# Token tiles loaded in turned layout, with 1/rms spread over partitions by a small matmul

## The chip, the cores and the metric

The kernel runs on the 8 cores of one Trainium2 chip. Each core computes the output of its own 128 tokens; nothing is exchanged between cores. The metric is the device time in microseconds (us) of the slowest core.

## The reference

A block of a diffusion backbone: 1024 latent tokens of width 1024 and 256 context tokens. Cut to what matters:

```python
h_x = rms_norm(x, gain1) * (1 + sc1) + sh1          # sc1, sh1, ... = silu(c) @ w_ada + b_ada
h_c = rms_norm(ctx, gain1) * (1 + csc1) + csh1
u, q, k, v, g, ga, gb = split(h_x @ w_in)
y_four = fft2(u over positions and channels).real @ four_w_out
# bidirectional retention: sums of decayed k^T v over all other tokens and the context
o = retention(rope(q), rope(k), v, state from h_c @ w_in[k, v])
y_ret = (silu(g) * group_norm(o)) @ ret_w_out
x = x + g1 * ((sigmoid(ga) * y_four + sigmoid(gb) * y_ret) @ w_out)
x = x + g2 * (relu(h2 @ w_mlp1) ** 2 @ w_mlp2)      # h2 = modulated rms_norm of the new x
out = rms_norm(x, final_gain)
```

All data are fp32. Each fp32 product is built from a high and a low part of both factors, in three matmuls.

## The kernel before, in words

Each core goes through the whole token mixer for keys and values: ten tiles of 128 tokens, in the order seven other latent tiles (0 to 6), two context tiles (7 and 8) and the core's own tile (9, `OWN`). Engines run from programs of their own; every order and every wait is written out by hand with semaphores. What is on an engine's list runs in the order of that list, and each queue issues its transfers in order.

**Front part.** x (eight 512 KB tiles, `x_all`) comes in first, then the position table and eight 1 MB blocks of `w_ada`. ScalarE computes the root of the mean square of each latent tile (`token_root`), VectorE its reciprocal (`token_rstd`, counted by `rstd_done`). TensorE does the position transform (`dft`) and the modulation rows (`ada`). VectorE makes `sh1` and `a1` from those (`mod_done`), then turns the transform sums into `ch_raw` (`sum_of`), and TensorE makes the `u` product.

**Tile loop.** For tile i: VectorE multiplies the token rows with 1/rms (`normalize`, line 684, into one buffer `xh`); TensorE transposes `xh` in eight 128x128 matmuls into two PSUM banks (`turn`, line 1038); ScalarE applies scale and shift by channel from PSUM (`modulate`, line 451, into one buffer `h_raw`) and copies the high part (line 455); VectorE makes the low part (`split_h`, line 664). TensorE multiplies with the k and v weights (`product`, lines 1023 to 1025), and then adds the decayed k^T v of the tile before (`kv`, line 1119). VectorE rotates the keys (`keys`), weights the values (`values`, line 723), and between these adds blocks of the second modulation product, `ada2` (line 738): 32 blocks of 512 KB, spread over the ten iterations, whose loads the POOL queue issues into two buffers, each as soon as its block has been used (`ada2_free`).

Three things set the order around the change:

- VectorE's iteration i starts with `token_rstd` of a context tile (for i = 5 and 6 alone), then `normalize(i + 2)` and `split_h(i + 1)`; it ends with `values(i)`, which waits for the v product of tile i.
- TensorE's iteration i starts with `turn(i + 1)`; then k, v, `kv(i - 1)`.
- SP's queue loads the weight chunks in the order of `STREAM`. The chunks `v` go where `x_all` lay, so they wait for `normalize(1)`, and the chunks and tiles behind them wait in the queue too. The chunks from `g` 1 on go where the k and v weights lie, and wait for the last k product.

After the loop come the own products q, g, ga, gb, the retention of the own tile, the two output products, and the MLP. The x of the own tile stays in `xs[OWN % 2]` and is read by the first residual (`x1`).

Of the kernel before, what the change touches and what calls it, by code (L numbers as in the profile page):

```python
# [19 lines left out]
ALU = mybir.AluOpType  # L20
# [88 lines left out]
def program(nc, ins, out):  # L109
    with ExitStack() as ctx:  # L110
# [46 lines left out]
        xs = [place(f"xs{n}", o_x + 4 * KB * n, [P, D]) for n in range(2)]  # L157
        x1 = xs[OWN % 2]
        xh = place("xh", o_x + 8 * KB, [P, D])
        kT = place("kT", o_x + 8 * KB, [P, PAIRS, P])  # L160
        qT = place("qT", o_x + 10 * KB, [P, PAIRS, P])
        yp_hi = place("yp_hi", o_x + 12 * KB, [P, GROUPS, P], F32R)
        yp_lo = place("yp_lo", o_x + 14 * KB, [P, GROUPS, P], F32R)
        dmask = place("dmask", o_x + 12 * KB, [P, HEADS, P])

        o_h = 152 * KB
# [36 lines left out]
        def small(name, shape, dt=F32):  # L203
# [47 lines left out]
        w_in = [sem(f"w_in{s}") for s in range(SLOTS)]  # L251
        xs_in = [sem("xs_in0"), sem("xs_in1")]
        bias2_in = sem("bias2_in")
        ada2_in = [sem("ada2_in0"), sem("ada2_in1")]
# [18 lines left out]

        xhat_done, xT_done, hraw_done, hhi_done, hlo_done = (sem("xhat_done"), sem("xT_done"), sem("hraw_done"),
                                                             sem("hhi_done"), sem("hlo_done"))
# [27 lines left out]
        def two_banks(b):  # L303
            return ps[:, b:b + 2, :].rearrange("p b c -> p (b c)")

        def split_rest(engine, c, done, rows=slice(0, 4)):
# [13 lines left out]
        def _(sp):  # L320
# [17 lines left out]
            def load_tile(i):  # L338
                if i >= 4:

                    sp.wait_ge(xhat_done, i - 1)
                src = ins["x"][i] if i < OTHERS else ins["x"][NT - 1] if i == OWN else ins["ctx"][i - OTHERS]
                sp.dma_start(xs[i % 2][:], src).then_inc(xs_in[i % 2], 16)

# [32 lines left out]
            load_chunk(("g", 0))  # L377
            for i in range(6, TILES):
                load_tile(i)
            for c in STREAM[INDEX[("g", 1)]:]:  # L380
                load_chunk(c)
                if c == ("ga", 3):

                    sp.wait_ge(q_done, 1)
                    sp.dma_start(gn_b[:], ins["gn"].to_broadcast([P, RW])).then_inc(gn_in, 16)
                if c == ("w1", 4):

                    sp.wait_ge(y_done, 2)
                    sp.dma_start(fgain_b[:], ins["final_gain"].to_broadcast([P, D])).then_inc(fgain_in, 16)
# [29 lines left out]
        def _(act):  # L419
# [18 lines left out]
            def modulate(i):  # L438

                r = 1 if OTHERS <= i < OWN else 0  # L440
                act.wait_ge(xT_done, i + 1)
                if i == 0:
                    act.wait_ge(mod_done, 1)
                else:
                    act.wait_ge(hlo_done, i)
                if i >= 2:
                    act.wait_ge(v_mm, i - 1)
                else:
                    act.wait_ge(dft_done, NT)
                for k in range(KT):  # L450
                    ins_ = A(h_raw[:, k, :], ps[:, T_BANK + k // 4, (k % 4) * P:(k % 4 + 1) * P], ACT.Identity,  # L451
                             bias=sh1[:, k, r:r + 1], scale=a1[:, k, r:r + 1])
                ins_.then_inc(hraw_done, 1)
                act.wait_ge(hraw_done, i + 1)
                A(h_hi[i % 2][:], h_raw[:], ACT.Copy).then_inc(hhi_done, 1)  # L455

            def token_root(s):
                do.chain(A(junk[:], x_all[:, s, :] if s < NT else xs[(s - 1) % 2][:], ACT.Square, scale=D ** -0.5,
                           accum_out=ms[:, s:s + 1]))
                A(root[:, s:s + 1], ms[:, s:s + 1], ACT.Sqrt, bias=eps_t[:]).then_inc(root_done, 1)  # L460
# [53 lines left out]
            for i in range(TILES):  # L514
                if OTHERS <= i + 2 < OWN:
                    s = NT + i + 2 - OTHERS
                    act.wait_ge(xs_in[i % 2], 16 * (i // 2 + 1))
                    token_root(s)
                if 1 <= i < OWN:
# [129 lines left out]
        def _(dve):  # L649
# [25 lines left out]
            def normalize(i):  # L675

                col = i if i < OTHERS else NT - 1 if i == OWN else NT + i - OTHERS
# [5 lines left out]
                src = xs[i % 2][:] if i >= 2 else x_all[:, i, :]  # L683
                V.tensor_scalar(xh[:], src, rstd[:, col:col + 1], None, ALU.mult).then_inc(xhat_done, 1)

# [86 lines left out]
            do.chain(V.tensor_tensor(lg[:], lg[:], lw[:, 4, :], ALU.subtract))  # L772
            normalize(0)

# [15 lines left out]


            dve.wait_ge(dft_done, NT)
            dve.wait_ge(zero_in, 16)
# [45 lines left out]
            for i in range(TILES):  # L839
# [15 lines left out]
                if i == 7:  # L855

                    dve.wait_ge(yf_done, 2)
                    do.chain(V.tensor_tensor(dmask[:], dist[:, 0, :][:, None, :].to_broadcast([P, HEADS, P]),
                                             lg[:].rearrange("p (h z) -> p h z", z=2)[:, :, 0:1].to_broadcast([P, HEADS, P]),
# [152 lines left out]
        def _(pe):  # L1012
# [379 lines left out]
```

## Time and profile before

| | |
|---|---|
| median of 3 runs | 405.66 us (404.62 to 406.07) |
| the profiled execution | 405.64 us |
| its span on the slowest core (core 6) | 403.7 us |
| spans of the eight cores | 387.1 to 403.7 us |
| busy on core 6: PE, DVE, ACT, POOL | 350.3, 291.9, 215.7, 76.8 us |

PE is TensorE, DVE VectorE, ACT ScalarE, SP and POOL the queues that issue loads. The profile is of one execution; its time is 1.94 us above its longest span. PE is busy 87% of the span, but stages with different limits are added up in that: from 306 to 397 us (the MLP) PE is busy without a gap, in the 230 us that carry the change it is not.

### The profile page before, as it was taken

The numbers are of one execution on the slowest core, as the hardware profiler recorded it, in microseconds if no ns is written. First come the engines' busy times: TensorE is split into PE (matmuls) and PEld (weight loads), VectorE is DVE, ScalarE is ACT, GpSimd is POOL, SyncE is SP. The second block draws the span as 40 slices with busy tenths as digits, with TensorE's granted clock in tenths as the row PEclk, the third lists the DMA queues.
The fourth block names the chain that finished last, engine by engine and source line by source line (L and its number), as shares of the span: only waits on it lengthen the run. The fifth ranks groups of instructions, "written<-read, shape, count | busy, mean of one in ns | idle before, by whom it ended". The sixth has DMA issues, their size and how long they took to land.

```text
span 403.7 us, 4651 instructions; the slowest of 8 cores (387.1 to 403.7 us)
## 1 busy us (share of the span) xinstructions
PE 350.3 (87%) x1856; PEld 285.4 (71%) x1856; DVE 291.9 (72%) x287; ACT 215.7 (53%) x270; POOL 76.8 (19%) x50
## 2 busy tenths in 40 slices
PE   0899649989999999999989599578919999999993
PEld 0897229868878888888768478456817888888882
DVE  1784078549574798888752977977988499978594
ACT  4853047792404654534105646394435698777652
POOL 0000031541111111111117126433960000000000
PEclk9999768999999999999999799978968999999998
DMA  6999972995768546433479298906774999999901
GB/s 198 336 331 345 338 272 65 303 325 187 222 215 308 204 165 181 160 118 104 169 242 346 98 338 328 382 14 206 260 312 161 332 334 343 342 337 337 399 23 52
DMA packets 18773, 98.17 MB, mean 243 GB/s; under 512 B 2224, under 2 KB 3392, under 8 KB 10304
## 3 DMA queue, kind: packets, MB, share of 16 engines
q1 hardware_dynamic: 13680, 80.71, 57.6%
q0 software_dynamic: 4640, 16.80, 12.6%
q10 hardware_dynamic: 432, 0.37, 0.3%
q8 instruction: 15, 0.25, 0.2%
q14 instruction: 6, 0.05, 0.1%
HBM read 97.34 MB, written 0.52 MB: 242 GB/s over the span
## 4 chain that ended last, share of the span: by engine, by line
PE 28%; DVE 15%; DMA 9%; issue 3%; ACT 2%; DVEq 0%
PE ps L1023 8%; PE ps L1024 8%; PE ps L1025 8%; DMA ada_w<-in_ada 6%; DVE w_lo L309 3%; DMA w_raw<-in_w_stream 2%; DVE xs L946 2%; PE ps L1038 2%; DVE ada_acc L738 2%; ACT w_hi L429 1%; PE ps L1201 1%; DVE o_ret L910 1%; DVE y_sum L932 1%; DVE h_lo L664 1%; DVE vcat L723 1%
## 5 line engine op out<-in xcount | busy, mean ns | idle before, releaser
L429 ACT ACTIVATE w_hi<-w_raw 128x2048 fp32r<-128x2048 f32 x56 | 105.6, 1910 | 48.2 <-DMA w_raw<-in_w_stream 48.1
L309 DVE TENSOR_TENSOR w_lo<-w_raw,w_hi 128x2048 fp32r<-128x2048 f32 (+1 forms) x48 | 112.6, 2372 | 15.4 <-ACT w_hi L429 15.3
L1023 PE MATMUL ps<-w_hi,h_hi 128*128 128x512 f32 x288 | 115.4, 401 | 0.0
L1024 PE MATMUL ps<-w_lo,h_hi 128*128 128x512 f32 x288 | 113.3, 394 | 0.0
L1025 PE MATMUL ps<-w_hi,h_lo 128*128 128x512 f32 x288 | 113.1, 393 | 0.0
L309 POOL TENSOR_TENSOR w_lo<-w_raw,w_hi 128x2048 fp32r<-128x2048 f32 (+1 forms) x12 | 55.6, 4639 | 113.7 <-ACT w_hi L436 57.0
L738 DVE SCALAR_TENSOR_TENSOR ada_acc<-ada_w,silu_c,ada_acc 128x1024 f32<-128x1024 f32 x32 | 44.3, 1398 | 35.5 <-DMA ada_w<-in_ada 35.2
L1023 PEld LDWEIGHTS ps<-w_hi,h_hi 128*128 128x128 f32 x288 | 54.9, 191 | 12.2 <-DVE h_lo L664 0.6
L1025 PEld LDWEIGHTS ps<-w_hi,h_lo 128*128 128x128 f32 x288 | 54.8, 190 | 11.8
L1024 PEld LDWEIGHTS ps<-w_lo,h_hi 128*128 128x128 f32 x288 | 54.8, 190 | 11.1 <-issue 0.2
L451 ACT ACTIVATE h_raw<-ps,sh,a 128x128 f32<-128x128 f32 x80 | 29.0, 469 | 59.5 <-PE ps L1038 59.3
L414 POOL DMA_DIRECT2D ada_w<-in_ada x32 | 16.9, 529 | 107.8 <-DVE ada_acc L738 107.8
L1023 PE MATMUL ps<-tab_hi,x_hi 128*128 128x256 f32 x64 | 19.2, 300 | 12.0 <-DVE tab_lo L672 12.0
L1023 PE MATMUL ps<-w_hi,ffT_hi 128*128 128x512 f32 x64 | 25.6, 400 | 0.0
L1025 PE MATMUL ps<-w_hi,ffT_lo 128*128 128x512 f32 x64 | 25.0, 391 | 0.0
L1024 PE MATMUL ps<-w_lo,ffT_hi 128*128 128x512 f32 x64 | 24.9, 390 | 0.0
L1023 PEld LDWEIGHTS ps<-tab_hi,x_hi 128*128 128x128 f32 x64 | 12.9, 202 | 14.5 <-issue 14.5
L1038 PE MATMUL ps<-params,xh 128*128 128x128 f32 x88 | 13.6, 304 | 9.7 <-DVE xh L965 8.5
L1038 PEld LDWEIGHTS ps<-params,xh 128*128 128x128 f32 x88 | 11.1, 156 | 13.1 <-DVE xh L965 8.6
L1024 PE MATMUL ps<-tab_lo,x_hi 128*128 128x256 f32 x64 | 18.8, 293 | 0.0
L1025 PE MATMUL ps<-tab_hi,x_lo 128*128 128x256 f32 x64 | 18.7, 292 | 0.0
L664 DVE TENSOR_TENSOR h_lo<-h_raw,h_hi 128x1024 fp32r<-128x1024 f32 (+1 forms) x12 | 13.6, 1131 | 2.4 <-ACT h_hi L455 1.2
(179 smaller groups left out, 447.1 us busy)
## 6 DMA issues: line engine op xcount, KB each, us to landing
w_raw<-in_w_stream SPq DMA_DIRECT2D x58, 1024.0 KB, 9.6
ada_w<-in_ada POOLq DMA_DIRECT2D x32, 512.0 KB, 4.4
ada_w<-in_ada SPq DMA_DIRECT2D x8, 1024.0 KB, 23.0
x_all<-in_x SPq DMA_DIRECT2D x8, 512.0 KB, 10.3
xs<-in_x SPq DMA_DIRECT2D x6, 512.0 KB, 9.5
dft_raw<-in_dft SPq DMA_DIRECT2D x8, 128.0 KB, 9.7
xs<-in_ctx SPq DMA_DIRECT2D x2, 512.0 KB, 4.7
rope<-in_rope SPq DMA_DIRECT2D x1, 512.0 KB, 11.2
```

The lines of the kernel that those rows point to most:

```text
L309: engine.tensor_tensor(w_lo[s][:, rows, :], w_raw[s][:, rows, :], w_hi[s][:, rows, :].bitcast(F32), ALU.subtract).then_inc(done, 1)
L414: pool.dma_start(ada2_w[n % 2][:], ins["ada2"][n]).then_inc(ada2_in[n % 2], 16)
L429: A(w_hi[s][:], w_raw[s][:], ACT.Copy).then_inc(whi, 1)
L451: ins_ = A(h_raw[:, k, :], ps[:, T_BANK + k // 4, (k % 4) * P:(k % 4 + 1) * P], ACT.Identity, bias=sh1[:, k, r:r + 1], scale=a1[:, k, r:r ...
L664: return V.tensor_tensor(dst, src, hi.bitcast(F32), ALU.subtract)
L723: V.tensor_tensor(vcat[i % 2][:], src[:, :, None, :].to_broadcast([P, HEADS, 2, HD]), w[:, :, :, None].to_broadcast([P, HEADS, 2, HD]), AL ...
L738: ins_ = V.scalar_tensor_tensor(ada2_acc[:, q, :], ada2_w[n % 2][:], silu_c[:, k, 0:1], ada2_acc[:, q, :], ALU.mult, ALU.add)
L946: V.tensor_tensor(x1[:, cols], x1[:, cols], xh[:, cols], ALU.add).then_inc(done, 1)
L1023: M(dst, lhsT=l_hi, rhs=r_hi, start=first, stop=False, skip_group_check=shared)
L1024: M(dst, lhsT=l_hi, rhs=r_lo, start=False, stop=False, skip_group_check=shared)
L1025: return M(dst, lhsT=l_lo, rhs=r_hi, start=False, stop=last, skip_group_check=shared)
L1038: tr = nc.tensor.transpose(ps[:, bank, n * P:(n + 1) * P], src[:, t * P:(t + 1) * P], ident)
```

## The change

The host lays the ten tiles down a second time, turned: partition p holds channel k * 128 + p of every token, for k = 0 to 7 (`xt`). The loop loads these, and the eight transposes of each tile go. In the turned layout 1/rms belongs to a column, not to a partition. So one matmul per tile (`spread`, with a column of `rstd` repeated as the stationary operand and the identity as the moving one) writes 1/rms of the 128 tokens into all partitions of a PSUM strip of 128 columns, and `normalize` multiplies the turned tile with that strip. `modulate` then reads SBUF in place of PSUM. The eight latent strips are made together behind the last `ada`; the two context strips in TensorE's iterations 5 and 6. The context rows are still loaded as they were for their mean square, into a buffer of their own, and the own tile's rows once more for the residual. The core of the diff:

```diff
+        xhT = place("xhT", o_x + 8 * KB, [P, KT, P])
+        ctx_rows = place("ctx_rows", o_x + 12 * KB, [P, D])
             def load_tile(i):
-                if i >= 4:
+                if i >= 2:
                     sp.wait_ge(xhat_done, i - 1)
-                src = ins["x"][i] if i < OTHERS else ins["x"][NT - 1] if i == OWN else ins["ctx"][i - OTHERS]
-                sp.dma_start(xs[i % 2][:], src).then_inc(xs_in[i % 2], 16)
+                sp.dma_start(xs[i % 2][:], ins["xt"][i]).then_inc(xs_in[i % 2], 16)
+            def load_ctx(r):
+                sp.wait_ge(used, DONE[("fo", 1)])
+                if r:
+                    sp.wait_ge(root_done, NT + 1)
+                sp.dma_start(ctx_rows[:], ins["ctx"][r]).then_inc(ctx_in, 16)
             load_chunk(("u", 1))
+            load_tile(0)
+            load_tile(1)
             load_chunk(("k", 0))
                 sp.wait_ge(root_done, 4 * (n + 1))
-                sp.wait_ge(xhat_done, 2)
                 load_chunk(("v", n))
             load_chunk(("g", 0))
-            for i in range(6, TILES):
+            load_ctx(0)
+            load_tile(6)
+            load_ctx(1)
+            for i in range(7, TILES):
                 load_tile(i)
+            sp.wait_ge(xhat_done, TILES - 1)
+            sp.dma_start(x1[:], ins["x"][NT - 1]).then_inc(x1_in, 16)
             def modulate(i):
-                act.wait_ge(xT_done, i + 1)
+                act.wait_ge(xhat_done, i + 1)
-                    ins_ = A(h_raw[:, k, :], ps[:, T_BANK + k // 4, (k % 4) * P:(k % 4 + 1) * P], ACT.Identity,
+                    ins_ = A(h_raw[:, k, :], xhT[:, k, :], ACT.Identity,
             def normalize(i):
-                if i >= 2:
-                    dve.wait_ge(xs_in[i % 2], 16 * (i // 2))
-                dve.wait_ge(rstd_done, col + 1)
+                dve.wait_ge(xs_in[i % 2], 16 * (i // 2 + 1))
+                dve.wait_ge(rb_done, i - OTHERS + 2 if OTHERS <= i < OWN else 1)
                 if i:
-                    dve.wait_ge(xT_done, i)
-                V.tensor_scalar(xh[:], src, rstd[:, col:col + 1], None, ALU.mult).then_inc(xhat_done, 1)
+                    dve.wait_ge(hraw_done, i)
+                V.tensor_tensor(xhT[:], xs[i % 2][:].rearrange("p (k t) -> p k t", k=KT),
+                                dve_rows[:, None, :].to_broadcast([P, KT, P]), ALU.mult).then_inc(xhat_done, 1)
             do.chain(V.tensor_tensor(lg[:], lg[:], lw[:, 4, :], ALU.subtract))
-            normalize(0)
             dve.wait_ge(mod_done, 1)
+            normalize(0)
             dve.wait_ge(dft_done, NT)
-            def turn(i):
-                pe.wait_ge(xhat_done, i + 1)
-                if i:
-                    pe.wait_ge(hraw_done, i)
-                transposes(T_BANK, xh, range(4))
-                transposes(T_BANK + 1, xh, range(4, 8)).then_inc(xT_done, 1)
+            def spread(i):
+                return M(rows_of(i), lhsT=rstd[:, col:col + 1].to_broadcast([P, P]), rhs=ident, start=True, stop=True,
+                         skip_group_check=True)
-                if k == KT - 2:
-                    turn(0)
+            pe.wait_ge(rstd_done, NT)
+            for i in [*range(OTHERS), OWN]:
+                mm = spread(i)
+            mm.then_inc(rb_done, 1)
             for i in range(TILES):
-                if 1 <= i < OWN:
-                    turn(i + 1)
+                if OTHERS <= i + 2 < OWN:
+                    pe.wait_ge(rstd_done, NT + i + 2 - OTHERS + 1)
+                    pe.wait_ge(xhat_done, i + 3 - OTHERS)
+                    spread(i + 2).then_inc(rb_done, 1)
                     if i == 0 and kind == "k":
-                        turn(1)
                         channel_transform()
```

## Rows read from the trace of the kernel before

**Rows 1.** Spans and clocks of the cores.

```profile
core 1: 389.0 us, clock 0.965
core 3: 401.9 us, clock 0.950
core 6: 403.7 us, clock 0.946
```

**Rows 2.** Chain that ended last, 200 to 225 us: start, us, what.

```profile
208.63 10.73 DMA ada_w<-in_ada
```

**Rows 3.** Timeline, PE, core 6: start, us, line, count, [idle before, releaser].

```profile
146.96 1.09 PE L1038 MATMUL ps<-params,xh 128*128 128x128 f32 x8
159.92 1.09 PE L1038 MATMUL ps<-params,xh 128*128 128x128 f32 x8
198.16 1.09 PE L1119 MATMUL ps<-vcat,kr 128*64 128x128 f32 x16 [0.27 <-DVE vcat L723]
226.48 0.85 PE L1038 MATMUL ps<-params,kr 128*128 128x128 f32 x4 [2.58 <-DVE kr L705]
229.19 1.11 PE L1038 MATMUL ps<-params,kr 128*128 128x128 f32 x4 [1.86 <-DVE kr L705]
```

**Rows 4.** Timeline, DVE, core 6, tile loop.

```profile
102.49 1.28 DVE L738 SCALAR_TENSOR_TENSOR ada_acc<-ada_w,silu_c,ada_acc 128x1024 f32<-128x1024 f32 x1 [0.53 <-DMA ada_w<-in_ada]
156.56 1.22 DVE L723 TENSOR_TENSOR vcat<-ps,wdec 128x1024 f32<-128x1024 f32 x1
157.69 0.15 DVE L668 RECIPROCAL rstd<-root 128x1 f32<-128x1 f32 x1
219.45 4.98 DVE L738 SCALAR_TENSOR_TENSOR ada_acc<-ada_w,silu_c,ada_acc 128x1024 f32<-128x1024 f32 x1 [7.90 <-DMA ada_w<-in_ada]
```

**Rows 5.** Timeline, DVE, core 6, before the loop.

```profile
54.06 2.00 DVE L787 TENSOR_SCALAR a<-a 128x16 f32<-128x16 f32 x1
65.91 0.75 DVE L684 TENSOR_SCALAR xh<-x_all,rstd 128x1024 f32<-128x1024 f32 x1
79.44 2.73 DVE L309 TENSOR_TENSOR w_lo<-w_raw,w_hi 128x2048 fp32r<-128x2048 f32 x1 [3.46 <-ACT w_hi L429]
87.29 0.75 DVE L684 TENSOR_SCALAR xh<-xs,rstd 128x1024 f32<-128x1024 f32 x1 [5.12 <-DMA xs<-in_x]
```

**Rows 6.** Timeline, ACT, core 6.

```profile
57.29 0.63 ACT L491 ACTIVATE ch_hi<-ch_raw 128x512 fp32r<-128x512 f32 x1 [2.73 <-DVE ch_raw L799]
66.03 2.89 ACT L451 ACTIVATE h_raw<-ps,sh,a 128x128 f32<-128x128 f32 x8
109.21 0.58 ACT L527 ACTIVATE yf<-ps 128x512 f32<-128x512 f32 x1
```

**Rows 7.** Timeline, PE, core 6, the transposes of tile 0.

```profile
48.43 1.97 PE L1038 MATMUL ps<-params,xh 128*128 128x128 f32 x8
```

**Rows 8.** Timeline, POOL, core 6: its splits of weights.

```profile
53.68 2.34 POOL L309 TENSOR_TENSOR w_lo<-w_raw,w_hi 128x1024 fp32r<-128x1024 f32 x1 [53.23 <-ACT w_hi L436]
214.16 9.19 POOL L309 TENSOR_TENSOR w_lo<-w_raw,w_hi 128x2048 fp32r<-128x2048 f32 x2 [5.00 <-ACT w_hi L429]
```

**Rows 9.** Busy time by stretch, core 6: PE, PEld, DVE, ACT, POOL, PEclk, DMA, GB/s.

```profile
58.86:63.20 4.34, 4.34 (x21) 4.34 (x22) 4.30 (x5) 2.44 (x3) 2.37 (x1) 0.53 0.19 79
63.20:72.00 8.80, 8.80 (x75) 8.80 (x75) 7.00 (x9) 8.28 (x13) 0.00 (x0) 1.00 0.36 119
```

**Rows 10.** Waits of the SP queue, core 6: us in total, times, longest.

```profile
SPq L364 <- DVE xh L684: 27.0, 1, 27.0
```

**Rows 11.** Timeline, PE, core 1.

```profile
190.66 1.09 PE L1119 MATMUL ps<-vcat,kr 128*64 128x128 f32 x16
214.82 0.38 PE L1038 MATMUL ps<-params,kr 128*128 128x128 f32 x2
```

**Rows 12.** Timeline, DVE, core 1.

```profile
210.97 4.12 DVE L705 TENSOR_TENSOR kr<-rot_a,rot_b 128x512 f32<-128x512 f32 x1
```

**Rows 13.** Timeline, DVE, core 3.

```profile
158.73 0.15 DVE L668 RECIPROCAL rstd<-root 128x1 f32<-128x1 f32 x1
```

More of the change, by code:

```diff
@@ L157, in program @@
         xs = [place(f"xs{n}", o_x + 4 * KB * n, [P, D]) for n in range(2)]
-        x1 = xs[OWN % 2]
+        x1 = xs[1 - OWN % 2]
         xh = place("xh", o_x + 8 * KB, [P, D])
+        xhT = place("xhT", o_x + 8 * KB, [P, KT, P])
         kT = place("kT", o_x + 8 * KB, [P, PAIRS, P])
@@ L252, in program @@
         xs_in = [sem("xs_in0"), sem("xs_in1")]
+        x1_in, ctx_in = sem("x1_in"), sem("ctx_in")
         bias2_in = sem("bias2_in")
@@ L272, in program @@
         yf_done = sem("yf_done")
-        xhat_done, xT_done, hraw_done, hhi_done, hlo_done = (sem("xhat_done"), sem("xT_done"), sem("hraw_done"),
+        xhat_done, rb_done, hraw_done, hhi_done, hlo_done = (sem("xhat_done"), sem("rb_done"), sem("hraw_done"),
                                                              sem("hhi_done"), sem("hlo_done"))
@@ L304, in two_banks, with rows_of @@
             return ps[:, b:b + 2, :].rearrange("p b c -> p (b c)")
+        def rows_of(i):
+            n = i if i < OTHERS else OTHERS if i == OWN else i - OTHERS
+            return ps[:, T_BANK + n // 4, (n % 4) * P:(n % 4 + 1) * P]
         def split_rest(engine, c, done, rows=slice(0, 4)):
@@ L457, in token_root @@
             def token_root(s):
-                do.chain(A(junk[:], x_all[:, s, :] if s < NT else xs[(s - 1) % 2][:], ACT.Square, scale=D ** -0.5,
+                do.chain(A(junk[:], x_all[:, s, :] if s < NT else ctx_rows[:], ACT.Square, scale=D ** -0.5,
                            accum_out=ms[:, s:s + 1]))
@@ L515, in _ @@
                 if OTHERS <= i + 2 < OWN:
-                    s = NT + i + 2 - OTHERS
-                    act.wait_ge(xs_in[i % 2], 16 * (i // 2 + 1))
-                    token_root(s)
+                    r = i + 2 - OTHERS
+                    act.wait_ge(ctx_in, 16 * (r + 1))
+                    token_root(NT + r)
                 if 1 <= i < OWN:
@@ L675, in normalize @@
             def normalize(i):
-                col = i if i < OTHERS else NT - 1 if i == OWN else NT + i - OTHERS
-                if i >= 2:
-                    dve.wait_ge(xs_in[i % 2], 16 * (i // 2))
-                dve.wait_ge(rstd_done, col + 1)
+                dve.wait_ge(xs_in[i % 2], 16 * (i // 2 + 1))
+                dve.wait_ge(rb_done, i - OTHERS + 2 if OTHERS <= i < OWN else 1)
                 if i:
-                    dve.wait_ge(xT_done, i)
-                src = xs[i % 2][:] if i >= 2 else x_all[:, i, :]
-                V.tensor_scalar(xh[:], src, rstd[:, col:col + 1], None, ALU.mult).then_inc(xhat_done, 1)
+                    dve.wait_ge(hraw_done, i)
+                dve_rows = rows_of(i)
+                V.tensor_tensor(xhT[:], xs[i % 2][:].rearrange("p (k t) -> p k t", k=KT),
+                                dve_rows[:, None, :].to_broadcast([P, KT, P]), ALU.mult).then_inc(xhat_done, 1)
             def split_h(i):
@@ L857, in _ @@
                     dve.wait_ge(yf_done, 2)
+                    dve.wait_ge(root_done, TILES)
                     do.chain(V.tensor_tensor(dmask[:], dist[:, 0, :][:, None, :].to_broadcast([P, HEADS, P]),
@@ L944, in residual @@
                     dve.wait_ge(used, DONE[chunks[half]])
+                    if done is x1_done and half == 0:
+                        dve.wait_ge(x1_in, 16)
                     do.chain(V.tensor_tensor(xh[:, cols], ps[:, half, :], gate[:, cols], ALU.mult))
@@ L1057, in ada @@
                 mm.then_inc(ada_done, 1)
-            def turn(i):
-                pe.wait_ge(xhat_done, i + 1)
-                if i:
-                    pe.wait_ge(hraw_done, i)
-                transposes(T_BANK, xh, range(4))
-                transposes(T_BANK + 1, xh, range(4, 8)).then_inc(xT_done, 1)
+            def spread(i):
+                col = i if i < OTHERS else NT - 1 if i == OWN else NT + i - OTHERS
+                return M(rows_of(i), lhsT=rstd[:, col:col + 1].to_broadcast([P, P]), rhs=ident, start=True, stop=True,
+                         skip_group_check=True)
             pe.wait_ge(params_in, 16)
@@ L1318, in layouts, with turned @@
     }
+def turned(tiles):
+    n = tiles.shape[0]
+    return np.ascontiguousarray(tiles.reshape(n, P, KT, P).transpose(0, 3, 2, 1).reshape(n, P, D))
 def tile_order(core):
@@ L1385 @@
     for core in range(CORES):
-        own = {"x": np.ascontiguousarray(x[tile_order(core)]), **constants(core)}
+        mine = np.ascontiguousarray(x[tile_order(core)])
+        own = {"x": mine, "xt": np.concatenate([turned(mine[:OTHERS]), turned(shared["ctx"]), turned(mine[OTHERS:])]),
+               **constants(core)}
         maps.append({f"in_{k}": v for k, v in {**shared, **own}.items()})
```

## The prediction

> **What bounds the kernel now.** I read the spans of the cores first [rows 1], then the chain that ended last [rows 2], then PE, DVE, ACT and POOL in order of time over the 230 us that the change touches. The reader is to see two things.
>
> First, the chain does not run through PE in the tile loop, but through DVE and the loads of the ada2 blocks that DVE adds: the last block alone waits 10.73 us for its load [rows 2]. DVE is therefore almost a whole tile behind PE. TensorE's iteration 5 begins with the transposes at 146.96 [rows 3] and its k product starts at 148.05; DVE begins its own iteration 5 at 157.69, right after the values of tile 4 [rows 4]. PE's period there is 159.92 - 146.96 = 12.96 us, without idle time [rows 3]. So PE and DVE are both nearly full, and PE runs 9.6 us ahead.
>
> Second, that lead is partly lost behind the loop. PE starts the k product of tile 9 on core 6 at 198.16 + 1.03 = 199.2, and later waits 2.58 and 1.86 us for rotated keys [rows 3], because the last ada2 block came late and then stood 4.98 us instead of 1.28 [rows 4] while POOL split two weight chunks [rows 8]. After such pauses PE also runs for a while at half clock. From 199.2 to the end core 6 takes 403.7 - 199.2 = 204.5 us. Core 1 has no such wait: from 190.66 + 1.03 = 191.7 [rows 11] to 389.0 [rows 1] it takes 197.3 us. So a core whose PE is the late one needs 197.3 us from the k product of tile 9, even though its rotation of q also stands behind POOL (4.12 us) [rows 12]. What core 6 needs beyond that, 7.2 us, is slack that a later PE can eat.
>
> **The change, part by part.**
>
> *Front.* The transposes of tile 0 (1.97 us for eight at half clock [rows 7]) leave the gap before the last ada product; eight spread matmuls of the same shape come behind it, at about the same price. They are covered: `a1` is not finished by PE, but by a tiny DVE operation that stands from 54.06 to 56.06 [rows 5], until POOL's split that began at 53.68 ends [rows 8]. PE's part may come up to 2 us later at no cost; if POOL's split were earlier, up to 1.97 us would show. I take 0.
>
> `normalize` becomes a product of two tensors, one in PSUM. Its nearest row is `vcat` with the same shapes, 1.22 us [rows 4], against 0.75 [rows 5]: +0.47 each. `normalize(0)` moves from a time when DVE idles to just ahead of the first `sum_of`, and its tile comes behind the u chunks: 1.22 us and up to about 1 us of waiting, I take 1.75 in all. PE's u product starts that much later.
>
> `normalize(1)` now needs the single turned buffer free, so it waits until ScalarE has read tile 0. Before, it ran at 65.91 [rows 5], and ScalarE's `modulate(0)` ran 66.03 to 68.92 [rows 6]. With both 1.75 later, and 0.24 for the SBUF source (below), DVE stands from 67.7 to 70.9, and the k weights' low parts stand behind it. `normalize(1)` ends at 72.1, 5.4 us later than before.
>
> Against this, the v chunks, rope, fo and the tiles behind them no longer wait 27.0 us in the SP queue for `normalize(1)` [rows 10]. Two DVE waits go: 3.46 us for v 1 and 5.12 us for tile 2 [rows 5]. From 66.6 to 87.3 DVE had 20.7 us, 12.1 without these two; 72.1 + 12.1 = 84.2 for `normalize(2)`, against 87.29. With the longer `normalize` iteration 1 begins 2.7 us earlier (bounds: 5 earlier if more waits go, 1 later if the loads are no earlier).
>
> *Loop.* Transposes go from PE: 1.03 us for each of the eight tiles 2 to 9. They are worth nothing by themselves where DVE is the late one. DVE's four iterations 1 to 4 each grow by 0.47; in the first it is covered by a 0.53 us wait for a block [rows 4], so 1.4 us stay. DVE's iteration 5 starts at 157.69 - 2.7 + 1.4 = 156.4 on core 6, and by the same shift at 157.4 on core 3 (158.73 [rows 13]).
>
> `modulate` reads SBUF. Rows of 512 columns give 0.63 us from SBUF and 0.58 from PSUM [rows 6]: 0.03 to 0.05 for each of eight, 0.24 to 0.4 us for a tile, beside PE's work. The Trainium skill, VectorE: DVE Perf Modes, section on the TRN2 errata, has ScalarE paying 52 cycles more for an SBUF source than for PSUM; an estimate from that is 0.35 us for a tile, and the end would come out alike.
>
> *The added wait.* PE's iteration 5 now starts with a wait for `rstd` of the first context tile. DVE writes this as the first thing of its own iteration 5. So PE's lead is forbidden there: all PE's work, k and v of tile 5 first, is queued behind an operation that came 9.6 us after PE's start. The same wait stands in iteration 6. Call DVE's start of iteration 5 t:
>
> - `rstd` 0.15, one spread matmul, semaphores: 0.7 us (bounds 0.3, from 1.09 / 8 and a handover, and 1.2). k starts at t + 0.7.
> - PE has then idled some 12 us: without the transposes of tiles 2 to 5 it is there at 144 to 145. After an idle 5.1 us the granted clock was 0.53, the 1.2 GHz level, for 4.34 us, and then 1.00, 2.4 GHz [rows 9]; that loses 2.2 us (bounds 0 and 3).
> - k and v of a tile take 12.96 - 1.03 (turn) - 1.03 (kv) = 10.9 us: v ends at t + 13.8.
> - `values(5)` waits for v and takes 1.15: DVE's iteration 6 starts at t + 15.0, and PE's, with its wait, k at t + 15.7.
> - Iterations 6, 7 and 8 take PE 12.96 - 1.03 = 11.93 each, with no wait: k of tile 9 at t + 15.7 + 35.8 = t + 51.5. DVE is ahead of that: its iteration 8 began with the end of the values that PE awaited at 198.2 [rows 3], 40.5 after t; three longer `normalize` and two waits for ScalarE's reading (some 3 us in all) make it t + 45, and the low part that k of tile 9 needs is its first step.
>
> On core 6 that is 207.9, against 199.2: 8.7 us late, though each tile is a transpose shorter. PE is then the late one, as on core 1, so 197.3 us follow. The sum: core 6 ends at 156.4 + 51.5 + 197.3 = 405.2, core 3 at 406.2. With the 1.94 us around the span the slower gives 408.1; I forecast **408.0 us**, 0.6% over the median of 405.66 (the profiled 405.64 stands for it).
>
> *Extra loads.* Turned tiles 0 and 1, the two context tiles and own x: five times 512 KB more on the SP queue, about 2.6 MB. None is awaited by PE; the two context loads stand between loads of the loop. I put them at 0, with the price under the rivals.
>
> **The rivals.**
>
> *Faster: the early loads win back more than the wait takes.* The place is the start of DVE's iteration 5. By the sum a core's span is t + 248.8, so today's 403.7 is met at t = 154.9: that is the point from which it decides, 3.8 us ahead of today's t on core 3 and 2.8 on core 6, where I count 1.3. For it: from 27 us on the SP queue runs ahead, and DVE's waits for blocks beside loads in iterations 1 to 3 could shrink. Against: each block's load is issued only after its buffer was used, whatever SP did before; q 1, g 0 and their tiles still go out at the same events. With t at 151.5: 151.5 + 248.8 + 1.94 = 402.2 us.
>
> *Much slower: loads collide.* If each context load lies ahead of one ada2 block, the block waits about 1.5 us more: in the 10.73 us of the chain's load [rows 2] the block and the three chunks issued beside it came in, 3.5 MB, seven times 512 KB. That is 3 us by iteration 5; and if PE falls to half clock again at tile 6, 2.2 more: 408.0 + 5.2 = 413.2 us. The Trainium skill, DMA: Bandwidth & Descriptors, Issuing engines are not separate DMA queues, says that transfers of all issuing engines share the same 16 engines and interleave. No row isolates this price for a block.
>
> *The transposes were the bound.* If PE set the pace of the loop and the wait found `rstd` ready, eight times 1.03 would go: 397.4 us. Against: 157.69 [rows 4] stands 9.6 us behind 148.05 [rows 3].
>
> **How the numbers follow.** The forecast's mechanism has 0.58, with its own range 404.5 to 411.5; the collision 0.18, the faster rival 0.18, the transposes 0.06. A change within 0.5% (403.6 to 407.7 us) is about what a measurement of this kernel can't tell from none. Of the forecast's 0.58 some 0.26 lies inside and 0.32 above; of the faster rival 0.12 is below and 0.06 inside. Sum: faster 0.18, same 0.32, slower 0.50. The range 402.5 to 413.0 leaves out the last rival, and a part of the two ends.
>
> **What would show it.** In the profile after, PE should idle 10 to 13 us ahead of iteration 5, released by DVE `rstd` (line 668), with half clock behind it; k of tile 9 should start 6 to 10 us later on the slow cores; the waits for rotated keys should shrink or go; DVE should wait for ACT's `h_raw` ahead of `normalize(1)`; SP's 27 us wait should be gone, and the fast cores should lose more than the slow ones. I am wrong if PE finds `rstd` ready in iteration 5, or if iteration 5 of DVE starts before 153.

## The result, and the profile after

The changed kernel takes 413.54 us (median of ten runs) where the kernel before, on the same chip, took 405.58. In many runs, three of these ten among them, some or all cores of a die were granted a lower clock than the others: the ratio of 1.019 (413.10 us for the other seven; 95% interval 1.0163 to 1.0217) leaves those three out, and the table below takes of every run only the dies (four cores each) whose cores were all granted 0.925 or more. The forecast was 408.0 with a range of 402.5 to 413.0: the sign was right, the size was 5.5 us short, and the result lies just outside the range.

Spans of the cores after the change:

```profile
core 1: 404.7 us, clock 0.942
core 6: 410.9 us, clock 0.934
```

Core 1 lost 15.7 us, core 6 7.2 [rows 1]. As forecast, the cores that ended early before lost most.

The front of the loop, VectorE, core 6, after (start, us, line, [idle before, releaser]):

```profile
52.49 0.69 DVE L793 COPY mod_rows<-ps 128x512 f32<-128x512 f32 x1 [12.44 <-PE ps L1076]
57.41 0.18 DVE L805 TENSOR_TENSOR a<-a,params 128x16 f32<-128x16 f32 x1
59.77 1.22 DVE L701 TENSOR_TENSOR xhT<-xs,ps 128x1024 f32<-128x1024 f32 x1 [2.19 <-DMA xs<-in_xt]
60.91 0.68 DVE L816 TENSOR_TENSOR ch_raw<-ps,a 128x512 f32<-128x512 f32 x1
...
73.94 1.22 DVE L701 TENSOR_TENSOR xhT<-xs,ps 128x1024 f32<-128x1024 f32 x1 [3.35 <-ACT h_raw L470]
80.62 4.58 DVE L841 TENSOR_TENSOR qdec<-consts,lg 128x16 f32<-128x16 f32 x1
89.07 1.21 DVE L701 TENSOR_TENSOR xhT<-xs,ps 128x1024 f32<-128x1024 f32 x1
103.48 1.21 DVE L701 TENSOR_TENSOR xhT<-xs,ps 128x1024 f32<-128x1024 f32 x1
```

The same part in the kernel before, its first sum and the start of its iteration 1:

```profile
56.30 0.69 DVE L798 TENSOR_TENSOR ch_raw<-ps,a 128x512 f32<-128x512 f32 x1
...
100.08 0.74 DVE L684 TENSOR_SCALAR xh<-xs,rstd 128x1024 f32<-128x1024 f32 x1
```

TensorE and POOL there, core 6, after:

```profile
52.28 3.78 PE L1083 MATMUL ps<-params,rstd 128*128 128x128 f32 x16
55.86 1.01 PE L1059 MATMUL ps<-params,mod_rows 128*128 128x128 f32 x4
```

```profile
54.77 2.35 POOL L316 TENSOR_TENSOR w_lo<-w_raw,w_hi 128x1024 fp32r<-128x1024 f32 x1 [54.32 <-ACT w_hi L455]
79.86 5.30 POOL L316 TENSOR_TENSOR w_lo<-w_raw,w_hi 128x2048 fp32r<-128x2048 f32 x1 [13.09 <-ACT w_hi L448]
```

Three things are to be seen. The eight strips are 16 records and take 3.78 us, where eight transposes took 1.97 at the same half clock [rows 7]. Tile 0 came in 2.19 us after VectorE was free for it. And a product of 128x16 elements stood 4.58 us, until POOL's split of v 0 ended at 85.16. The first sum is 4.6 us later than before, the start of iteration 1 (`normalize(3)`) 3.4 us later.

The loop, TensorE, core 6, after:

```profile
160.19 0.79 PE L1083 MATMUL ps<-params,rstd 128*128 128x128 f32 x2 [8.41 <-DVE rstd L687]
175.67 0.49 PE L1083 MATMUL ps<-params,rstd 128*128 128x128 f32 x2 [0.36 <-DVE rstd L687]
211.27 1.09 PE L1140 MATMUL ps<-vcat,kr 128*64 128x128 f32 x16
236.52 0.66 PE L1059 MATMUL ps<-params,kr 128*128 128x128 f32 x4 [0.48 <-DVE kr L723]
```

VectorE beside it:

```profile
159.98 0.15 DVE L687 RECIPROCAL rstd<-root 128x1 f32<-128x1 f32 x1
175.46 0.15 DVE L687 RECIPROCAL rstd<-root 128x1 f32<-128x1 f32 x1
220.30 1.28 DVE L756 SCALAR_TENSOR_TENSOR ada_acc<-ada_w,silu_c,ada_acc 128x1024 f32<-128x1024 f32 x1
```

Busy time by stretch behind the wait (columns as in [rows 9]):

```profile
160.00:166.00 6.00, 5.81 (x15) 4.65 (x16) 5.06 (x6) 0.00 (x0) 0.00 (x0) 0.51 0.53 176
166.00:215.00 49.00, 48.64 (x259) 39.18 (x258) 36.53 (x43) 16.91 (x30) 6.33 (x12) 1.00 0.39 129
```

TensorE stood 8.41 us for the reciprocal that VectorE writes at the start of its iteration 5, then ran at half clock, and then 49 us without a pause. The last ada2 block no longer waits (7.90 us before, [rows 4]), and the rotated keys cost 0.48 us where they cost 2.58 and 1.86 [rows 3]: the late engine is TensorE now. The page's chain says the same, PE 44% where it was 28%, DMA 3% where it was 9%:

```profile
PE 44%; DVE 10%; DMA 3%; ACT 2%; issue 1%; DVEq 0%
```

Spans of these dies, in us, over all runs:

| kernel | dies | slowest of the four, median (lowest to highest) | mean of the four |
|---|---|---|---|
| before | 51 | 402.5 (400.3 to 404.0) | 397.0 |
| the wait alone, in the kernel before | 2 | 414.2 (414.1 to 414.4) | 408.8 |
| changed | 19 | 410.4 (407.4 to 413.4) | 407.3 |
| changed, context strips behind v | 3 | 411.6 (411.4 to 411.6) | 406.3 |
| changed, latent strips early | 1 | 410.3 | 406.4 |
| changed, `normalize(0)` later | 3 | 408.7 (406.7 to 409.5) | 404.4 |
| changed, both (the front edit) | 3 | 406.3 (404.4 to 408.5) | 403.3 |
| front edit, context strips behind v | 4 | 407.6 (407.5 to 409.3) | 403.4 |
| changed, reciprocal early | 4 | 407.1 (406.3 to 411.2) | 402.6 |
| front edit and reciprocal early | 3 | 405.1 (403.9 to 406.1) | 399.6 |
| the same, k 0 first, v 0 by VectorE | 1 | 405.0 | 400.1 |
| the same, tile 2's load ahead of fo 1 | 16 | 403.1 (400.7 to 404.8) | 398.1 |

Dies of one kernel differ by 4 to 6 us (before, changed), so a median of one to four dies is uncertain by 1 us or more. The time of a whole run is some 2.5 us above the median of the slowest core (2.6 before, 2.7 for the changed kernel, 2.3 in the last row): about 1.9 us lie around the longest span, and the slower of the two dies counts. Times below that are worked out from this table are estimates with these 2.5 us.

### The profile page after: what moved, and what is told of

Read it like the earlier page. It is cut to its first block, busy times and chain, and to the rows that moved or that the text cites. A ratio compares the mean times of both kernels' runs of the same rounds, so it can differ in the third digit from the quotient of the medians.

```text
span 410.9 us, 4532 instructions; the slowest of 8 cores (404.1 to 410.9 us)
## 1 busy us (share of the span) xinstructions
PE 348.5 (85%) x1796; PEld 283.8 (69%) x1796; DVE 294.7 (72%) x287; ACT 218.5 (53%) x270; POOL 78.1 (19%) x50
## 4 chain that ended last, share of the span: by engine, by line
PE 44%; DVE 10%; DMA 3%; ACT 2%; issue 1%; DVEq 0%
PE ps L1044 13%; PE ps L1046 13%; PE ps L1045 13%; DMA w_raw<-in_w_stream 3%; DVE w_lo L316 3%; DVE xs L967 2%; PE ps L1059 2%; PE ps L1223 2%; ACT w_hi L448 1%; DVE kr L723 1%; DVE o_sq L932 1%; PE ps L1140 1%; DVE y_sum L951 0%; DVE xh L966 0%; PE ps L1238 0%
## 5 line engine op out<-in xcount | busy, mean ns | idle before, releaser
L316 POOL TENSOR_TENSOR w_lo<-w_raw,w_hi 128x2048 fp32r<-128x2048 f32 (+1 forms) x12 | 56.9, 4747 | 117.3 <-ACT w_hi L455 61.6
L470 ACT ACTIVATE h_raw<-xhT,sh,a 128x128 f32<-128x128 f32 x80 | 31.9, 482 | 63.8 <-PE ps L1046 63.8
L1046 PEld LDWEIGHTS ps<-w_hi,h_lo 128*128 128x128 f32 x288 | 55.1, 191 | 11.9
L756 DVE SCALAR_TENSOR_TENSOR ada_acc<-ada_w,silu_c,ada_acc 128x1024 f32<-128x1024 f32 x32 | 40.7, 1283 | 23.0 <-DMA ada_w<-in_ada 22.7
L1044 PEld LDWEIGHTS ps<-tab_hi,x_hi 128*128 128x128 f32 x64 | 13.5, 210 | 16.3 <-issue 16.3
L701 DVE TENSOR_TENSOR xhT<-xs,ps 128x1024 f32<-128x1024 f32 x10 | 12.2, 1215 | 8.6 <-ACT h_raw L470 5.5
L1044 PE MATMUL ps<-ch_hi,w_hi 128*128 128x256 f32 x32 | 9.9, 310 | 6.6 <-DVE ch_lo L683 6.6
L683 DVE TENSOR_TENSOR h_lo<-h_raw,h_hi 128x1024 fp32r<-128x1024 f32 (+1 forms) x12 | 13.6, 1130 | 0.9 <-ACT h_hi L623 0.8
```

The costliest lines, as they stand in the source:

```text
L316: engine.tensor_tensor(w_lo[s][:, rows, :], w_raw[s][:, rows, :], w_hi[s][:, rows, :].bitcast(F32), ALU.subtract).then_inc(done, 1)
L470: ins_ = A(h_raw[:, k, :], xhT[:, k, :], ACT.Identity, bias=sh1[:, k, r:r + 1], scale=a1[:, k, r:r + 1])
L683: return V.tensor_tensor(dst, src, hi.bitcast(F32), ALU.subtract)
L701: V.tensor_tensor(xhT[:], xs[i % 2][:].rearrange("p (k t) -> p k t", k=KT), dve_rows[:, None, :].to_broadcast([P, KT, P]), ALU.mult).then_ ...
L756: ins_ = V.scalar_tensor_tensor(ada2_acc[:, q, :], ada2_w[n % 2][:], silu_c[:, k, 0:1], ada2_acc[:, q, :], ALU.mult, ALU.add)
L1044: M(dst, lhsT=l_hi, rhs=r_hi, start=first, stop=False, skip_group_check=shared)
```

## The experiments

**The wait alone, in the kernel before.** TensorE waits in iterations 5 and 6 for the reciprocal of the next context tile; transposes, loads and `normalize` stay as they were.

```diff
+                if OTHERS <= i + 2 < OWN:
+                    pe.wait_ge(rstd_done, NT + i + 2 - OTHERS + 1)
                 if 1 <= i < OWN:
                     turn(i + 1)
```

> The kernel before with nothing but the added wait: TensorE's iterations 5 and 6 start only after VectorE's rstd of the context tile. Theory (the wait costs): t = 157.7 stays, k of tile 9 at t + 15.7 + 3 x 12.96 = t + 54.6 = 212.3, then 197.3 and 1.9: 411.5 us, 6 above the kernel before. Rival (it is eaten by slack): 405 to 407 us.

TensorE, core 4:

```profile
157.53 1.97 PE L1038 MATMUL ps<-params,xh 128*128 128x128 f32 x8 [10.36 <-DVE rstd L668]
175.64 1.13 PE L1038 MATMUL ps<-params,xh 128*128 128x128 f32 x8 [2.56 <-DVE rstd L668]
```

The slowest core goes from 402.5 to 414.2 us, 11.7 more, some 417 us of time. The wait sets the end by itself; it is dearer here than either forecast: the transposes stand behind it, the first eight at half clock (1.97 us), and a second stall of 2.56 us follows. It is also dearer than the whole change. That TensorE, rid of its transposes, makes up more behind the wait is a likely reason; no run isolates it.

**The context strips behind the v product.** The wait and the strip's matmul move from the head of TensorE's iteration to just ahead of `kv(i - 1)`.

```diff
-                if OTHERS <= i + 2 < OWN:
-                    pe.wait_ge(rstd_done, NT + i + 2 - OTHERS + 1)
-                    pe.wait_ge(xhat_done, i + 3 - OTHERS)
-                    spread(i + 2).then_inc(rb_done, 1)
...
+                if OTHERS <= i + 2 < OWN:
+                    pe.wait_ge(rstd_done, NT + i + 2 - OTHERS + 1)
+                    pe.wait_ge(xhat_done, i + 3 - OTHERS)
+                    spread(i + 2).then_inc(rb_done, 1)
                 if i:
                     kv(i - 1)
```

> Of the changed kernel only the place of the two context strips differs: TensorE's wait for the context tile's rstd and its spread matmul stand just ahead of kv(i - 1), not at the head of iterations 5 and 6. Theory (the added wait costs): the 8.4 us idle ahead of iteration 5 goes; VectorE's iteration 5 still starts near 160, k of tile 9 starts near 203 instead of 212.3, 198 to 204 us follow: 408 to 410 us, 3 to 5 below the changed kernel. Rival (the late start of the loop costs, the wait only eats slack): the idle time goes but the end moves by 1 us at most, 412 to 413.

The slowest core took 411.6, some 414 us of time: the forecast of 408 to 410 missed. The idle time went and the end did not come earlier, which is what the rival named (412 to 413). TensorE, core 4, and then VectorE:

```profile
153.82 0.49 PE L1083 MATMUL ps<-params,rstd 128*128 128x128 f32 x2
167.86 0.38 PE L1083 MATMUL ps<-params,rstd 128*128 128x128 f32 x2
224.77 0.66 PE L1059 MATMUL ps<-params,kr 128*128 128x128 f32 x4 [1.71 <-DVE kr L723]
227.48 0.87 PE L1059 MATMUL ps<-params,kr 128*128 128x128 f32 x4 [2.05 <-DVE kr L723]
```

```profile
154.40 1.22 DVE L701 TENSOR_TENSOR xhT<-xs,ps 128x1024 f32<-128x1024 f32 x1 [0.64 <-issue]
168.34 1.22 DVE L701 TENSOR_TENSOR xhT<-xs,ps 128x1024 f32<-128x1024 f32 x1 [1.75 <-issue]
```

TensorE waits no more, but the strip is now late for VectorE: `normalize` begins 0.1 us behind the strip's end, after standing 0.64 and 1.75 us. VectorE is the late engine again, and the waits for rotated keys of the kernel before (1.71 and 2.05 us) are back. So this run turned the wait round; it did not take it away, and its number, though near the rival's, is no price for it.

**The same with the front edit** (below).

> Both edits together. Theory: the two costs are separate and add up: VectorE's iteration 5 near 157, no idle time of TensorE ahead of its own, 404 to 407 us, about the kernel before. Rival: if either alone carries the loss, this equals the better of the two alone within 1 us.

Slowest core 407.6, some 410 us of time, against the forecast of 404 to 407: the same miss. It is no better than the front edit alone (406.3).

**The reciprocal early.** VectorE writes it in the middle of the iteration before; the strip's matmul stays at the head of TensorE's iteration.

```diff
-                if OTHERS <= i + 2 < OWN:
-                    token_rstd(NT + i + 2 - OTHERS)
...
+                if OTHERS <= i + 3 < OWN:
+                    token_rstd(NT + i + 3 - OTHERS)
                 ada2(ADA2_STEPS[i][0])
```

> The changed kernel, with VectorE's reciprocal for the two context tiles moved from the start of its iterations 5 and 6 to the middle of its iterations 4 and 5, behind the split of the q weights there. ScalarE has the root at 147.5 us and TensorE arrives at its iteration 5 at 151.5, VectorE would write the reciprocal near 151.7; so TensorE's idle time of 8.4 us and the half clock behind it should go, and the matmul stays at the head of the iteration. Theory (behind the wait VectorE and its blocks are the next to be late, so only a part comes back): from VectorE's iteration 5 to the end 245.5 to 247 us in place of 250; time 408.5 to 410.5. Rival 1 (TensorE's work brought forward is worth its whole price of 8.7 us): 404 to 406. Rival 2 (nothing comes back, the blocks set the end either way): 412 to 414.

> The early reciprocal alone, beside the front edit alone on the same chip. Theory (the wait is one of two prices): slowest core 406.5 to 409 us of span, time 408.5 to 411. Rival (the wait costs nothing at the end, as the run that moves the matmul behind the v product suggested): slowest core 410 to 412, time 412 to 414.

Slowest core 407.1 over all its runs (from 410.4), some 409.6 us of time; mean of the cores 402.6 (from 407.3). TensorE's idle time ahead of iterations 5 and 6 goes from 8.4 and 0.4 us to 1.9 and 0 on core 6, and ahead of iteration 5 from 8.4 to 11.9 over the eight cores to 0 to 3.4 over cores 0, 1, 6 and 7 of the run shown:

```profile
146.85 0.56 PE L1083 MATMUL ps<-params,rstd 128*128 128x128 f32 x2 [1.92 <-DVE rstd L687]
160.80 0.49 PE L1083 MATMUL ps<-params,rstd 128*128 128x128 f32 x2
```

The theory holds: taking the wait's stall away gives back 3.3 us on the slowest core and 4.7 in the mean, not its whole price, because VectorE and its blocks are the next to be late: on these four cores VectorE stands 4.8 to 8.5 us for the last block, and TensorE again waits for rotated keys (0.4 to 3.3 us and 2.1).

**The front, half by half.** The latent strips go into gaps that TensorE has between the ada products (first half), and `normalize(0)` behind the first two sums (second half).

```diff
+                if k == 4:
+                    pe.wait_ge(rstd_done, NT)
+                if k in (4, 5):
+                    for i in [*range(OTHERS), OWN][4 * (k - 4):4 * (k - 3)]:
+                        mm = spread(i)
...
-            normalize(0)
...
             split_u_back(0)
+            normalize(0)
```

> The changed kernel with the first half of the front edit alone: the eight latent strips made in the gaps behind the fifth and sixth ada product. Read at VectorE's first sum, counted from its copy of the modulation rows: 2.1 us before the change (median of the cores), 7.9 after it. Theory (both the strips, 2.8 us, and the wait for turned tile 0 with its normalize, 2.2 and 1.2 us, delay it, but the later of the two sets it, and that is the tile): the first sum stays at 6.5 to 8 us. Rival (the strips are the price, the tile would have come in meanwhile): 4 to 5.5 us.

> The changed kernel with the other half alone: normalize of tile 0 behind the first two sums. Theory (the tile's load is what the first sum waited for; the strips are left): the first sum stands 4.5 to 5.5 us behind the copy of the modulation rows, and iteration 1 begins 2 to 4 us earlier than after the change (50.1 us behind the copy, mean of the cores). Rival (the strips hold all of it): 7 to 8 us and nothing earlier.

VectorE with early strips alone, core 6:

```profile
50.80 0.69 DVE L793 COPY mod_rows<-ps 128x512 f32<-128x512 f32 x1 [11.80 <-PE ps L1076]
52.23 0.17 DVE L800 TENSOR_TENSOR sh<-ps,params 128x16 f32<-128x16 f32 x1 [0.75 <-PE ps L1059]
...
58.32 1.22 DVE L701 TENSOR_TENSOR xhT<-xs,ps 128x1024 f32<-128x1024 f32 x1 [5.41 <-DMA xs<-in_xt]
59.46 0.68 DVE L816 TENSOR_TENSOR ch_raw<-ps,a 128x512 f32<-128x512 f32 x1
```

VectorE with the later `normalize(0)` alone, core 0:

```profile
51.47 0.69 DVE L793 COPY mod_rows<-ps 128x512 f32<-128x512 f32 x1 [12.02 <-PE ps L1076]
54.56 0.17 DVE L800 TENSOR_TENSOR sh<-ps,params 128x16 f32<-128x16 f32 x1 [2.39 <-PE ps L1059]
...
54.85 1.41 DVE L804 TENSOR_SCALAR a<-a 128x16 f32<-128x16 f32 x1
...
56.50 0.69 DVE L815 TENSOR_TENSOR ch_raw<-ps,a 128x512 f32<-128x512 f32 x1
59.96 1.22 DVE L701 TENSOR_TENSOR xhT<-xs,ps 128x1024 f32<-128x1024 f32 x1
```

Counted from the copy of the modulation rows, the first sum comes 7.1 to 8.9 us later with early strips (theory 6.5 to 8; six of eight cores a little above), 3.0 to 5.1 with the later `normalize(0)`, five of eight cores 4.9 to 5.1 (theory 4.5 to 5.5). Before, it was 2.1 on six cores, 3.97 on core 6 and 4.34 on core 4. With the later `normalize(0)` iteration 1 begins 46.8 us behind the copy in the mean of the cores (50.1 after the change), 3.3 earlier (theory 2 to 4). So the tile's load set the first sum in the changed kernel, and the strips were hidden behind that load. Once it is out of the way they cost 2.9 us, on core 0 in two parts: VectorE waits 2.39 us for the transposed rows where it waits 0.75 without strips, and `a` comes late enough to meet POOL's split (1.41 us for 0.17). The slowest core goes the same way: 410.3 and 408.7, from 410.4.

**Both halves.**

> Of the changed kernel only the front differs: the eight latent strips are made in two groups of four behind the fifth and sixth ada product, where TensorE waited for loads, and normalize(0) stands behind the first split_u_back instead of ahead of the first sum. Theory (the added wait costs most): the first sum starts 3 to 4.6 us earlier, VectorE's iteration 5 only some 2 to 4 earlier, TensorE still idles ahead of it: 409 to 411 us. Rival (the front costs all): 405 to 407 us.

> Both halves of the front edit, nothing else, timed beside the early reciprocal alone on the same chip. Theory (the two prices add up, front some 5 us in the mean of the cores and 3 on the slowest): slowest core 404 to 407.5 us of span, time 406 to 409.5. Rival (with the wait still there the front is hidden behind it): slowest core 409 to 411, time 411 to 413.

TensorE, core 6, with both:

```profile
42.37 1.16 PE L1083 MATMUL ps<-params,rstd 128*128 128x128 f32 x8
45.93 1.16 PE L1083 MATMUL ps<-params,rstd 128*128 128x128 f32 x8
52.34 0.66 PE L1059 MATMUL ps<-params,mod_rows 128*128 128x128 f32 x4 [0.88 <-DVE mod_rows L793]
```

The first sum is back at 2.1 us on most cores, and the slowest core at 406.3, 4.1 below the changed kernel (the mean of the cores 4.0), or some 408.8 us of time: inside the second forecast, between the theory and the rival of the first. TensorE still idles 8.3 to 11.3 us ahead of iteration 5 (cores 0, 1, 6 and 7 of the run shown), as the first forecast said. The delay of the front goes through to the end.

**Front edit and early reciprocal.**

> The same with the front changed as well: the eight latent strips are made four at a time in the gaps behind the fifth and sixth ada product, and the first normalize stands behind the first two sums. Theory (the late sums at the front, 5 us, go through to the end because VectorE is full from there on): VectorE's iteration 5 begins 102 to 103 us behind its copy of the modulation rows in place of 107.6, the time is 403 to 405.5. Rival (the tile loop catches the front up by its loads or blocks): 408 to 410, as with the early reciprocal alone.

Slowest core 405.1, mean 399.6; its one run that is in the table with both dies took 408.1 us, beside 404.12, 405.10 and 405.38 of the kernel before on the same chip. The forecast of 403 to 405.5 was missed by 2.6, the rival's 408 to 410 just met, though the front did come through in part: VectorE's iteration 5 begins 102.9 to 104.2 us behind its copy on cores 2 to 5 (theory 102 to 103). VectorE, core 4, the starts of its iterations 5 and 6, and its last block:

```profile
150.86 1.21 DVE L701 TENSOR_TENSOR xhT<-xs,ps 128x1024 f32<-128x1024 f32 x1
163.37 1.21 DVE L701 TENSOR_TENSOR xhT<-xs,ps 128x1024 f32<-128x1024 f32 x1
...
211.33 2.13 DVE L756 SCALAR_TENSOR_TENSOR ada_acc<-ada_w,silu_c,ada_acc 128x1024 f32<-128x1024 f32 x1 [6.53 <-DMA ada_w<-in_ada]
```

The kernel before, core 6, two of the same starts:

```profile
157.94 0.75 DVE L684 TENSOR_SCALAR xh<-xs,rstd 128x1024 f32<-128x1024 f32 x1
170.17 0.75 DVE L684 TENSOR_SCALAR xh<-xs,rstd 128x1024 f32<-128x1024 f32 x1
```

Both prices show, and on the slowest core they seem to overlap: 4.1 and 3.3 alone, 5.3 together (in the mean 4.0 and 4.7, together 7.7). With both gone an iteration takes VectorE 12.5 us where it took 12.23, and the last block is awaited again: the eight transposes taken from TensorE are worth nothing here.

**VectorE's stalls ahead of the loop.** The low part of k 0 is made ahead of `normalize(1)`; VectorE, not POOL, makes that of v 0.

```diff
-POOL_LO = [("v", 0), ("g", 1), ...
+POOL_LO = [("g", 1), ...
...
-            normalize(1)
             split_lo(("k", 0))
+            normalize(1)
...
+            split_lo(("v", 0))
             split_lo(("v", 1))
```

> The same again with two more moves ahead of the loop: the low part of k 0 is made ahead of normalize of tile 1 (it fills 2.3 of the 3.6 us in which VectorE waits for ScalarE's reading of tile 0), and the low part of v 0 is made by VectorE (2.3 us) and no longer by POOL, behind whose split a VectorE operation of 128x16 elements stood 4.4 us. Theory (VectorE's stalls ahead of the loop are what the turned tiles cost): iteration 1 of VectorE begins 3 to 4.4 us earlier than without the moves, the time is 399.5 to 402. Rival 1 (the next in line, tile 2's load or the blocks, takes their place): 403 to 405.5. Rival 2 (POOL's operations were free and VectorE's 2.3 us come on top): 405 to 407.

VectorE, core 6:

```profile
70.22 0.17 DVE L840 TENSOR_TENSOR qdec<-consts,lg 128x16 f32<-128x16 f32 x1
82.54 1.22 DVE L700 TENSOR_TENSOR xhT<-xs,ps 128x1024 f32<-128x1024 f32 x1 [6.00 <-DMA xs<-in_xt]
```

The stall behind POOL is gone (0.17 us for 4.58), and what rival 1 named came: VectorE now waits 6.00 us for tile 2. The slowest core stays at 405.0, from one die alone; that is some 407.5 us of time, above the theory and both rivals, so how much of it VectorE's extra 2.3 us are isn't settled.

**Tile 2's load ahead of fo 1.**

```diff
             load_chunk(("fo", 0))
+            load_tile(2)
             load_chunk(("fo", 1))
-            load_tile(2)
             load_tile(3)
```

> The kernel with the front edit, the early reciprocal and VectorE's two moves, and with the load of tile 2 issued ahead of the second fo chunk. Without this, VectorE's normalize of tile 2 waits 6.0 us for that load (core 6, until 82.54, 34.5 us behind the copy of the modulation rows; before the change it was 35.0 behind it on core 6), as SP issues it only at 63.7, behind a chunk that waits for the u product. Theory (this load's place in the queue is what the front's other gains ran into): the normalize of tile 2 comes at 29 to 31 us behind the copy, iteration 1 some 3 us earlier, the slowest core takes 401 to 403.5 us of span, the time is 403 to 405.5. Rival (16 DMA engines are full until 82 us, so the second fo chunk and the first blocks come later by as much): normalize 29 to 31, but iteration 1 no earlier, the slowest core 404.5 to 406.5, time 406.5 to 408.5.

VectorE, core 7, tile 2 and the last block:

```profile
82.47 1.22 DVE L700 TENSOR_TENSOR xhT<-xs,ps 128x1024 f32<-128x1024 f32 x1 [0.99 <-DMA xs<-in_xt]
218.27 5.12 DVE L755 SCALAR_TENSOR_TENSOR ada_acc<-ada_w,silu_c,ada_acc 128x1024 f32<-128x1024 f32 x1 [8.58 <-DMA ada_w<-in_ada]
```

The theory holds: `normalize(2)` comes 29.0 to 30.4 us behind the copy, iteration 1 43.2 to 44.4 (45.2 to 48.1 without the move), the slowest core takes 403.1, and the time against the kernel before is 1.0019, 95% interval 0.9977 to 1.0061: no difference that can be measured. So what the change cost can be taken back by placing its pieces, but nothing is won: the end still waits for the last block (8.58 us, and 5.12 behind POOL), as before the change [rows 4].

## Why the prediction was right in sign and short in size

The change added 8.0 us where 2.3 were forecast, and 413.54 us lies above the range's end of 413.0. The wait came much as described; the front of the loop did not. The terms on core 6, each against what it measured:

| step | forecast | measured |
|---|---|---|
| first sum, against 56.30 | +1.75 | +4.6 |
| `normalize(1)` ends | 72.1 | 75.1 |
| `normalize(2)` starts | 84.2 | 89.07 |
| iteration 1 starts (100.08 before) | 2.7 earlier | 3.4 later |
| iterations 1 to 4 (57.61 before) | +1.4 | -1.1 |
| VectorE's iteration 5, t | 156.4 | 159.98 |
| k of tile 9 | t + 51.5 | t + 52.3 |
| from there to the end | 197.3 | 198.6 |

**The step that failed** is the front: "with the longer `normalize` iteration 1 begins 2.7 us earlier". It began 3.4 us later, a miss of 6.1: 3.0 up to the end of `normalize(1)`, 1.9 from there to `normalize(2)`, 1.2 behind that. Three terms carry the first two parts:

- "I take 1.75 in all" for `normalize(0)` and its tile. The tile came in only at 59.8, 2.19 us after VectorE was ready, and the half-by-half runs show that this load, queued behind the u chunks, set the first sum: without early strips or with them it stays near 8 us behind the copy. The bound of "up to about 1 us of waiting" was too small.
- The strips "of the same shape" as transposes, "I take 0". They took 3.78 us for 1.97, and POOL's split, meant to cover them, hid only a part: `a` was ready at 57.41 + 0.18 = 57.6, 1.3 us behind the first sum of before. In the changed kernel the later load hid that too; by themselves they delay the first sum by 2.9 us.
- "72.1 + 12.1 = 84.2": two waits were struck out (3.46 and 5.12 us, [rows 5]) as if nothing were late next. Next was POOL: its split of v 0 now fell onto VectorE's products, 4.58 us for one of 0.17 us. And when that was taken away, tile 2's load was next. The Trainium skill, SBUF — State Buffer, Who interferes with whom, states that a VectorE instruction with two SBUF inputs contends with a GpSimd instruction that reads SBUF, and that the shared port pair is an exclusive lock; the rows agree: `qdec` has two SBUF inputs, and its 4.58 us end at 85.20, with POOL's split at 85.16. Smaller waits went, so the stretch took 14.0 us instead of 12.1.

The last 1.2 us came behind `normalize(2)`, most of it from one more wait, for the high part of a weight chunk:

```profile
93.43 4.49 DVE L316 TENSOR_TENSOR w_lo<-w_raw,w_hi 128x2048 fp32r<-128x2048 f32 x2 [1.07 <-ACT w_hi L448]
```

The loop gave 2.5 us of that back. VectorE's waits for blocks in iterations 1 to 4 of core 6, added up from the timeline, are 13.6 us (seven waits) where they were 16.7 (eight); that a later start finds more blocks in place is likely, and was not tried. It speaks against the rival of colliding loads, which wanted longer waits there.

**What was right.** The bound: TensorE ran ahead of VectorE, and taking the transposes away won nothing. The last run agrees, which is the fastest of the changed ones and no faster than the kernel before, though it also holds each longer `normalize`. (The 10.73 us of [rows 2] are the length of the last block's load; VectorE stood 7.90 us for it [rows 4]. The sum did not use either.) The added wait: TensorE idled, released by the reciprocal, and half clock followed. It idled 8.41 us on core 6 and up to 11.9 on the others instead of 10 to 13: on core 6 VectorE's t came 3.6 us later than forecast, but TensorE came at 151.8 instead of 144 to 145, some 7 later, since the late front holds up its products too. The path behind it, t + 51.5 and 197.3, held within 0.8 and 1.3 us; as t was late, k of tile 9 started 13.1 us later than before, not 6 to 10. The waits for rotated keys went, SP's 27.0 us wait went [rows 10], VectorE waits for `h_raw` ahead of `normalize(1)` (3.35 us), and `modulate` from SBUF takes 3.19 us for 2.89 [rows 6], 0.30 more where 0.24 to 0.4 was given:

```profile
123.90 3.19 ACT L470 ACTIVATE h_raw<-xhT,sh,a 128x128 f32<-128x128 f32 x8 [10.08 <-PE ps L1046]
```

The sum of the misses is 3.6 at t, 0.8 and 1.3: 5.7 us, which is 410.9 - 405.2.

**What stays open.** With front and wait mended 2.6 us are left on the slowest core (405.1 against 402.5). Each longer `normalize` (0.47 us) is in VectorE's pace of 12.5 us for 12.23, and tile 2's load in the queue is worth some 2 of them (405.0, from one die, to 403.1); the price of the five extra loads by themselves, and of each `normalize` by itself, was not tried. In the changed kernel SP's queue waits 17.7 us for ScalarE's root ahead of the second context load and 16.3 us for `normalize` ahead of the own rows, two waits that the kernel before lacks; what they cost is open too.

## What to carry to other kernels

Work taken from the engine that is ahead is worth nothing as long as it is ahead; ask first which engine the added waits and the moved steps stand on, and move a small result that another engine awaits (here a reciprocal of 0.15 us) to where its input is ready, not to where it was convenient. A load that gets a new consumer early in a stage must be priced by its place in the queue, with the row of what is queued ahead of it. When a wait is struck out of a sum, name what is late next: here it was POOL, and behind POOL another load.

## What the runs showed of the hardware

An fp32 matmul of 128x128 by 128x128 left two records here and took about twice the transpose of the same shape: eight take 3.78 us against 1.97 [rows 7] at half clock, and 2 x 1.16 = 2.32 against 1.09 [rows 3] at full clock. The Trainium skill, FP8 and Floating Point Precision, TensorE Precision Notes, has four passes for a true fp32 product; the rows here count no passes, they show a factor of 1.9 and 2.1 in time over a transpose.
